# GLA in a decoder trunk: operands prepared one chunk ahead, the decay ahead of the loads, the sample state into consumed slots

## The edit

1. PE's logit products wait for `rows7` (a copy that frees pA and pB) and no longer for the loads. The waits for the loads now stand on PE in front of chunk 0, on ACT in front of the Silu of z, which comes after the cuts of G.logit, and on DVE in front of the first operands.
2. There are two sets of the scan and operand buffers, by even and odd chunk: tA, tB, qs, qi and one half of slot 4 for even, parts of slot 5 and the other half of slot 4 for odd. DVE is split into `scan(c)` and `operands(c)`. Scan and exps of chunk c+1 come before or during chunk c, and `operands(c+1)` between chunk c's mask and its norm. The norm comes before the state update. PE waits also for `G{c-1}.gated`.
3. The gain of z moves from the start to chunk 0, before its gating. The add of output tile 0 comes right after scan(0).
4. SP loads the sample state into slot 1 and the v rows into slot 4 once PE is done with chunk 3's `in`, not once chunk 3 is gated.

```diff
+                ahead.upto("G3.ready")
+                sp.wait_ge(pe_done, pe_at.at(L, "G3.in"))
+                sp.dma_start(flat(1), ins["s_gla"][L]).then_inc(gla_state_landed, 16)
+                rows_of_v(L, gla_state_landed, "g_v", 4)
                 ahead.upto("G3.out")
                 sp.wait_ge(dve_done, dve_at.at(L, "G3.gated"))
-                sp.dma_start(flat(4), ins["s_gla"][L]).then_inc(gla_state_landed, 16)
-                rows_of_v(L, gla_state_landed, "g_v", 5)
                 store_state(L, gla_stored, "gla_p", st[2])
...
             def gla(L):
-                act.wait_ge(gla_landed, 16 * 3 * (L + 1))
-                act.activation(slot[2], slot[2], ACT.Silu)
                 act.wait_ge(dve_done, dve_at.at(L, "G.abs"))
...
                 cuts.upto("G.logit")
+                act.wait_ge(gla_landed, 16 * 3 * (L + 1))
+                act.activation(slot[2], slot[2], ACT.Silu).then_inc(act_done, act_at.step("G.silu"))
+                exps(0)
+                for c in range(NCH):
                     cuts.upto(f"G{c}.ready")
                     act.wait_ge(pe_done, pe_at.at(L, f"G{c}.in"))
                     act.activation(kn[:, :], pB[:, 0:256], ACT.Copy)
                     act.activation(vn[:, :], pA[:, :], ACT.Copy).then_inc(act_done, act_at.step(f"G{c}.kv"))
+                    if c + 1 < NCH:
+                        exps(c + 1)
                     cuts.upto(f"G{c}.in")
...
             def gla(L):
-                pe.wait_ge(gla_landed, 16 * 3 * (L + 1))
+                pe.wait_ge(act_done, act_at.at(L, "rows7"))
...
+                scan(0)
+                adds.upto("G.logit")
+                dve.wait_ge(gla_landed, 16 * 3 * (L + 1))
+                operands(0)
+                scan(1)
+                adds.upto("G0.ready")
+                for c in range(NCH):
                     dve.wait_ge(pe_done, pe_at.at(L, f"G{c}.in"))
...
                     adds.upto(f"G{c}.in")
+                    if c + 1 < NCH:
+                        operands(c + 1)
                     dve.wait_ge(pe_done, pe_at.at(L, f"G{c}.out"))
-                    add_state(st[2], lambda a, r: tA[r, 256 + a // 2 * C + C - 1:256 + a // 2 * C + C])
                     norm(L, f"G{c}", pD, False)
+                    add_state(st[2], lambda a, r: gb_(c)[r, 256 + a // 2 * C + C - 1:256 + a // 2 * C + C])
+                    if c + 2 < NCH:
+                        scan(c + 2)
                     adds.upto(f"G{c}.out")
+                    if c == 0:
+                        dve.wait_ge(act_done, act_at.at(L, "G.silu"))
+                        gain(slot[2], "gg")
+                        dve.drain()
                     gated(L, f"G{c}", slot[2], c)
-                sv, vb = (flat(i).rearrange("p (b k v) -> p b k v", b=B, k=2) for i in (4, 5))
+                    if c + 1 < NCH:
+                        adds.upto(f"G{c + 1}.ready")
+                sv, vb = (flat(i).rearrange("p (b k v) -> p b k v", b=B, k=2) for i in (1, 4))
```

More of the change, by code:

```diff
@@ L804, in gla, with exps @@
                 cuts.upto("G.logit")
-                for c in range(NCH):
-                    b = lambda k, n=C: tA[:, k * C:k * C + n]
+                act.wait_ge(gla_landed, 16 * 3 * (L + 1))
+                act.activation(slot[2], slot[2], ACT.Silu).then_inc(act_done, act_at.step("G.silu"))
+                def exps(c):
+                    tb, td, ke = gb_(c), gd_(c), gke(c)
+                    b = lambda k, n=C: tb[:, k * C:k * C + n]
                     act.wait_ge(dve_done, dve_at.at(L, f"G{c}.bq"))
-                    act.activation(tB[:, 256:512], tB[:, 0:256], ACT.Exp)
-                    act.activation(tA[:, 256:512], tA[:, 0:256], ACT.Exp)
+                    act.activation(td[:, 256:512], td[:, 0:256], ACT.Exp)
+                    act.activation(tb[:, 256:512], tb[:, 0:256], ACT.Exp)
                     for i in range(C // GSUB):
@@ L1075, in retention, with recurrent_out @@
                 sample_out(L, "Rs", 4)
-            def recurrent_out(L, tag, state):
+            def recurrent_out(L, tag, state, qi=qi):
                 for k in range(2):
@@ L1170, in gla @@
                     pe.wait_ge(dve_done, dve_at.at(L, f"G{c}.ready"))
+                    if c:
+                        pe.wait_ge(dve_done, dve_at.at(L, f"G{c - 1}.gated"))
+                    ke, qs = gke(c), gqs(c)
                     for a in range(4):
@@ L1678, in gla, with scan @@
                 log_sigmoid(t, soft)
-                gain(slot[2], "gg")
                 dve.drain()
                 dve.tensor_scalar(t, t, 1.0 / 16.0, None, ALU.mult).then_inc(dve_done, dve_at.step("G.decay"))
-                for c in range(NCH):
+                two = lambda ap: ap.rearrange("p (k t) -> p k t", k=2)
+                def scan(c):
                     j, x = cols(c)
+                    tb, td = gb_(c), gd_(c)
                     dve.drain()
                     for k in range(2):
-                        dve.tensor_tensor_scan(tA[:, k * C:k * C + C], cn("ones"), t[:, k, j, x], 0.0, ALU.mult, ALU.add)
+                        dve.tensor_tensor_scan(tb[:, k * C:k * C + C], cn("ones"), t[:, k, j, x], 0.0, ALU.mult, ALU.add)
@@ L1687, in gla @@
                     dve.drain()
                     for k in range(2):
-                        mids = tA[:, k * C + GSUB // 2 - 1:k * C + C:GSUB]
-                        last = dve.tensor_tensor(tB[:, k * C:k * C + C].rearrange("p (i t) -> p i t", t=GSUB),
-                                                 tA[:, k * C:k * C + C].rearrange("p (i t) -> p i t", t=GSUB),
+                        mids = tb[:, k * C + GSUB // 2 - 1:k * C + C:GSUB]
+                        last = dve.tensor_tensor(td[:, k * C:k * C + C].rearrange("p (i t) -> p i t", t=GSUB),
+                                                 tb[:, k * C:k * C + C].rearrange("p (i t) -> p i t", t=GSUB),
@@ L1693, in gla, with operands @@
                                                  bcast(mids, 2, [P, C // GSUB, GSUB]), ALU.subtract)
                     last.then_inc(dve_done, dve_at.step(f"G{c}.bq"))
+                def operands(c):
+                    j, x = cols(c)
                     dve.wait_ge(act_done, act_at.at(L, f"G{c}.exp"))
-                    two = lambda ap: ap.rearrange("p (k t) -> p k t", k=2)
-                    dve.scalar_tensor_tensor(two(qs), q[:, 0:2, j, x], DK ** -0.5, two(tB[:, 256:512]), ALU.mult, ALU.mult)
```

25 lines of the change are left out of this document (15 added, 10 removed).

## What the kernel has to compute

```python
log_a = log_sigmoid(g_lr @ wg2 + bg2) / 16
def gla(q, k, v, log_a, S0):            # chunks of 128 tokens
    def step(S, xs):
        qc, kc, vc, ac = xs
        b = cumsum(ac, axis=2)
        rel = where(tri, b[:, :, :, None, :] - b[:, :, None, :, :], -inf)
        att = einsum('bhtd,bhsd,bhtsd->bhts', qc, kc, exp(rel))
        o = att @ vc + (qc * exp(b)) @ S
        S = exp(b_last) * S + einsum('bhsd,bhsv->bhdv', kc * exp(b_last - b), vc)
        return S, o
g_out = rms_head_norm(o) * silu(g_z)
```

## The kernel as it stood

| | us |
|---|---|
| median of three runs | 3385.0 |
| lowest and highest | 3380.56, 3394.63 |
| the profiled execution | 3393.79 |
| its span, first to last instruction | 3392.0 |
| PE busy | 2850.4 (84%) |
| DVE, ACT, POOL busy | 1347.7, 958.6, 1086.8 |
| mean granted TensorE clock | 0.882 of 2.4 GHz |

### Its profile

The page is one execution under the profiler, slowest core; times in us unless marked ns, Lnnn a source line. Parts: engine busy times, 40 slices in busy tenths (PEclk is TensorE's granted clock), DMA queues, the critical chain, the costliest instruction groups (busy, mean ns, idle before and its releaser), DMA issues.

```text
span 3392.0 us, 55535 instructions
## 1 busy us (share of the span) xinstructions
PE 2850.4 (84%) x21122; PEld 2712.0 (80%) x21122; DVE 1347.7 (40%) x2586; ACT 958.6 (28%) x1735; POOL 1086.8 (32%) x829
## 2 busy tenths in 40 slices
PE   4999888788968778899978997887997786897996
PEld 4989777778957678789978996777797776887996
DVE  4169245413243434233332772553133334331434
ACT  3222322112232232233332222221123223332431
POOL 2324312443311322134432342226333113221442
PEclk9979888799977878899987998898998787888998
DMA  4424412444521522333333344216534125232332
GB/s 139 112 63 116 154 48 68 132 135 144 172 79 47 139 92 60 84 91 92 90 104 90 91 113 128 76 54 186 156 102 163 55 60 163 55 76 83 90 90 87
DMA packets 179772, 346.25 MB, mean 102 GB/s; under 512 B 20928, under 2 KB 38096, under 8 KB 175104
## 3 DMA queue, kind: packets, MB, share of 16 engines
q1 hardware_dynamic: 155456, 285.44, 29.9%
q10 hardware_dynamic: 17856, 33.02, 2.7%
q0 software_dynamic: 6272, 25.17, 2.3%
HBM read 294.42 MB, written 49.14 MB: 101 GB/s over the span
## 4 chain that ended last, share of the span: by engine, by line
PE 72%; DVE 11%; ACT 4%; DMA 4%; issue 3%; SPq 2%; POOL 1%; DVEq 1%; ACTq 0%; POOLq 0%
PE gp L1001 56%; PE gp L1362 2%; DMA raw<-in_w_in 2%; DVE xl L1411 1%; PE pC L1204 1%; PE pC L1284 1%; DVE sl L1702 1%; PE pC L1306 1%; POOL sl L648 1%; PE pC L1252 1%; DVE on L1435 1%; DMA sl<-out_u 1%; PE pD L1081 1%; PE pD L1083 1%; PE pA L1086 1%
## 5 line engine op out<-in xcount | busy, mean ns | idle before, releaser
L639 POOL TENSOR_TENSOR wl<-raw,wh 128x512 fp32r<-128x512 f32 x752 | 1016.0, 1356 | 2131.9 <-ACT wh L703 2114.0
L1001 PE MATMUL gp<-xh,wh 128*128 128x260 f32 x6016 | 1270.0, 293 | 145.7 <-POOL wl L639 69.5
L1001 PE MATMUL gp<-xl,wh 128*128 128x260 f32 x6016 | 1245.7, 290 | 0.0
L1001 PE MATMUL gp<-xh,wl 128*128 128x260 f32 x6016 | 1243.0, 289 | 0.0
L1001 PEld LDWEIGHTS gp<-xh,wh 128*128 128x128 f32 x6016 | 970.7, 197 | 159.3 <-issue 101.6
L1001 PEld LDWEIGHTS gp<-xl,wh 128*128 128x128 f32 x6016 | 964.9, 196 | 0.0
L1001 PEld LDWEIGHTS gp<-xh,wl 128*128 128x128 f32 x6016 | 961.7, 195 | 0.0
L703 ACT ACTIVATE wh<-raw 128x512 fp32r<-128x512 f32 x752 | 469.9, 630 | 1569.4 <-PE gp L1001 1474.1
L1995 DVE TENSOR_TENSOR ub<-ub,sl 128x520 f32<-128x520 f32 x32 | 32.4, 1014 | 223.8 <-ACT ub L977 223.8
L1773 DVE MAX8 sl<-sl 40x8 f32<-40x1025 f32 x64 | 78.2, 1221 | 19.7 <-DMA sl<-tmp_scores 8.6
L1775 DVE FIND_INDEX8 sl<-sl 40x8 uint32<-40x1025 f32 x64 | 77.5, 1211 | 0.0
(11 more groups left out here) (393 smaller groups left out, 2688.6 us busy)
## 6 DMA issues: line engine op xcount, KB each, us to landing
raw<-in_w_in SPq DMA_DIRECT2D x496, 256.0 KB, 3.1
raw<-in_w_out SPq DMA_DIRECT2D x128, 256.0 KB, 3.0
raw<-in_w_gate SPq DMA_DIRECT2D x128, 256.0 KB, 3.0
out_u<-ub ACTq DMA_DIRECT2D x124, 260.0 KB, 2.1
sl<-out_u SPq DMA_DIRECT2D x28, 1040.0 KB, 11.1
sl<-tmp_usr SPq DMA_DIRECT2D x24, 256.0 KB, 8.0
h<-in_x SPq DMA_DIRECT2D x4, 1040.0 KB, 8.3
tmp_mix<-sl SPq DMA_DIRECT2D x4, 1040.0 KB, 5.3
```

The source lines that it names most:

```text
L639: pool.tensor_tensor(wl[s][:, :, :], raw[s][:, :, :], wh[s][:, :, :].bitcast(F32), ALU.subtract)\
L1001: last = pe.matmul(gp[q][:, j, 0:HALF], w[s][:, k, :], x[:, k0 + k, j, :], start=(start and k == 0 and w is wh and x is xh), stop=(stop an ...
```

## Timing with the edit

Faster: a run takes 2.4% less time than it did.

The changed kernel takes 3304.5 us (median; 3299.9 to 3311.4), against 3387.4 for the kernel before in the same comparison: a ratio of 0.9757 (95% interval 0.9728 to 0.9785), 2.4% faster. The prediction had 3315 us, 69.9 less than before; measured are 82.9 less, and the time lies inside its range of 3280 to 3340. The profiled execution took 3311.4 us, its span 3309.6, 82.4 less than the span of before.

The account below looks back on a forecast made before the run. PE, 72% of the chain that ended last, was taken as the bound, with time won where it waits or runs at its lower clock. 18.8 + 32.5 + 18.6 = 69.9 us off 3385.0 gave 3315 us, range 3280 to 3340.

Parts of the forecast that it names:

- Part A: Start of the GLA stage, both layers: first transpose 12.1 and 11.6 us earlier, less 4.9 of clock in chunk 0: 18.8 us.
- Part B: Chunks 1 to 3, both layers: operand waits go, 17.9 us of idling, and 14.6 us of clock come back: 32.5 us.
- the two chunks 0: Chunks 0 of the kernel before, without a gap in front: 12.5 us a stretch, taken for chunks 1 to 3 instead of 14.9.
- The covers: Slack hiding DVE's work in the chunks behind PE's: 2.4 us at the norm, 1.4 at the tile add, the thinnest.
- Part C: From the last turn to the sample products: earlier sample state load, 15.1 us less 5.8, so 9.3 a layer, 18.6 us.
- The stall: PE waiting 3.5 us for the tile add, as POOL's cuts delay DVE's sample work up to 3.9; 2.3 of clock follow.
- 1, the clock doesn't recover: Rival, chunks: the small in-products bring the grant down, so Part B is only 17.9 us; 3330 us, chance 0.15.
- 2, all overlaps freely: Rival, whole change: everything overlaps and the stretches run at full clock; 3278 to 3295 us, chance 0.10.
- 3, DVE as the bound: Rival, chunks: POOL blocks norm or scan too, each chunk keeps a wait, Part B about 0; 3347 us, chance 0.10.
- 4, starved weights: Rival, chunk 3: weight loads queued behind 2 MB starve PE, from 3 us of delay; 3334 us, chance 0.07.
- 5, ACT's queue: Rival, chunks: exps ahead of two cuts make these about 11.5 us late in each of eight chunks; 3407 us, chance 0.02.
- 6, the change undone by a late DMA: Rival: PE's items, operands or sample work still hang on a late DMA; about 3378 us, chance 0.03.

Follow-up runs that it names:

- e6: The changed kernel, but ACT holds the three cuts of G0.ready until DVE has made chunk 0's operands; 0.975 of the kernel before.
- e9: The changed kernel with only 4 of the 32 small in-products of each chunk, so attention within chunks is incomplete; a single run took 3276.6 us.
- e10: The changed kernel with G0.ready's cuts held until chunk 0's operands are made and the output tile's add ahead of the sample work; 3295 us.
- e8: The changed kernel with G0.ready's cuts held for chunk 0's operands, the Silu of z behind them, the tile add ahead of sample work; 3289 and 3284 us.

## Looking back

### Why the prediction was right, and where its sizes were off

**Part A, start: 18.8 forecast, 17.3 measured.** The path was the forecast one: low parts, six items in 19.63 us (forecast 20.2), cut, Silu with its load, exps, two operand steps, five L1725 in 4.58 (forecast 4.62). From the low parts' end to the first transpose it took 33.7 us (forecast 34.1), with an idle wait of 5.4 (5.2). The gains on this piece were 12.4 and 10.6 us (12.1 and 11.6). Chunk 0 then took 15.2 and 15.4 us for its stretch, so the loss was 5.7 and not 4.9. Blocking by POOL was the right choice between the bounds, as e6 shows. The table load cost its 1.28 us: the ACTIVATE began 0.02 us behind it, so the drain that the Trainium skill adds (page "ScalarE: Activation LUTs", section "What ACT_TABLE_LOAD costs") is again not in the rows.

**Part B, chunks: 32.5 forecast, 36.8 measured.** The idle part is exact, 17.9 us. The mis-sized term is the clock: 14.6 forecast from the two chunks 0 of before, 12.5 a stretch; measured 18.9, as the six stretches came to 13.2, 11.8 and 10.3 in each layer, 11.75 on the mean. Two of the six are shorter than any stretch that the prediction had seen. Single stretches lie as far apart as 10.3 and 13.2 for reasons that it did not have, so that its 12.5 came within 0.8 of their mean is in part luck. I took the two chunks 0 for what a fully fed PE pays, but they are two draws of something that also goes to no loss at all. The covers held with more to spare than the count had. Chunk 0 of layer 1, DVE, whose in-products ended at 1233.25:

```profile
1238.08 1.36 DVE L1725 TENSOR_TENSOR sl<-sl 128x64 f32<-128x64 f32 x5
...
1246.39 1.13 DVE L1455 TENSOR_SCALAR on<-pD,sm 128x128 f32<-128x128 f32 x4
...
1250.27 0.69 DVE L1419 TENSOR_TENSOR h<-h,gp 128x520 f32<-128x520 f32 x1
...
1253.30 0.69 DVE L1462 TENSOR_TENSOR sl<-pC,sl 128x512 f32<-128x512 f32 x1
```

The operands of chunk 1 were ready 6.2 us after the in-products (forecast 11.0, since POOL was idle at that moment), normed at 14.3 (14.6), the add at 17.7 (19) and the gating at 20.7 (24). Chunks 0 and 1 began 35.5 us apart, outside the 32 to 34 that the prediction gave as a sign, because of chunk 0's stretch of 15.2; the others 33.6 and 32.2.

**Part C, sample state: 18.6 forecast, 21.5 measured.** The tail fell by 10.8 us in each layer where 9.3 was forecast. The stall was 2.5 us and not 3.5, and the 96 matmuls behind it took 13.35 and not 13.92. Blocking was there, though milder than taken. DVE's sample work in layer 1:

```profile
1352.37 3.59 DVE L1528 TENSOR_TENSOR sl<-sl 128x512 f32<-128x512 f32 x4
1356.04 3.38 DVE L1764 TENSOR_TENSOR sl<-sl,kn 128x1024 f32<-128x1024 f32 x2
1359.50 3.22 DVE L1766 TENSOR_TENSOR sl<-sl 128x2048 f32<-128x2048 f32 x1
```

The same three took 2.50, 2.36 and 2.29 us before, together 3.0 less; I had taken 3.9. The loads did no harm to SP's weights.

**The rivals.** 1, the clock doesn't recover: refuted in its size, but its mechanism is real, as e9 shows. The small products alone bring the grant down; it just does not happen in every chunk. 2, all overlaps freely: no, the waits of 5.4 and 2.5 us and the stretches of 13 to 15 us stand there. 3, DVE as the bound: no wait for a norm or an add in any chunk. 4, starved weights: PE ran from chunk 3 to the tail without a wait for one. 5, ACT's queue: no, its exps ended 4.1 us after the in-products in chunk 0, far from the 14.2 at which it decides; 6, the change undone by a late DMA: no, the items began 0.06 us behind the low parts.

**What stays open.** Which chunk loses its clock. The four layers profiled of the change (two executions) agree within 0.3 us in every stretch, so it is not chance alone. But e6 and e10 have the same code up to the tail and starts only 0.3 us apart in layer 1, and there the falls stand in other chunks (13.2, 11.8, 10.3 against 13.2, 13.3, 11.8). By what rule, these traces don't tell.

### What to carry to other kernels

Price a wait by what would have held the engine next, not by its length: here 16.5 us of waiting cost 6.9 a layer, and one add of 0.7 us in the wrong place cost 8. Where PE's idling stands in front of small matmuls, the clock behind it can cost as much again, as it did for the six waits of 3 us; when the last gap went (5.4 us in front of chunk 0), that second half did not follow in full, and e9 shows that small matmuls bring the grant down by themselves. Before elementwise work on DVE is put on the path, look at what POOL does at that moment, for holding POOL back by a few us was worth a factor of 3.4 on it.

### What the runs showed of the hardware

- In chunks 1 to 3 the stretches of every kernel with all 32 products come in few lengths, 10.3, 11.8, 13.2, 14.5 and 15.9 us, at mean grants of 1.00, 0.86, 0.74, 0.65 and 0.58: the loss comes in pieces of about 1.5 us.
- With all 32 products a continuously busy PE had stretches at 0.74 (e8); with 4 of them, it stood at 1.00 in each of six chunks (chunks 1 to 3 of e9, both layers).
- The blocking between DVE and POOL goes both ways, a factor of 3.4 on five small DVE products (4.58 us against 1.36) and up to 1.7 on POOL's cuts (2.17 us against 1.29).
